# A head norm inverted on 8 partitions, a wait moved, and dummy products at a seam

## What was changed

The squares' sum is taken with a 128x8 matrix per chunk, so that it lies on 8 partitions (a head each) by 256 tokens. Root, bound and inversion act on 8x256. Four products with an 8x128 matrix then spread the inverse to 128 partitions in PSUM, placed after the sixth gate product, and VectorE multiplies `kk` with PSUM directly. TensorE takes the sum before the LoRA gate's products, and its wait for the squares moves with it; VectorE inverts ahead of `logprev`. The wait for `bonus_done` goes from ahead of `products(0)` to ahead of the first gate product behind `products(1)`. At the seam, 8 and 5 dummy products are added before and behind the transposes. GpSimd builds the two new constant matrices.

```diff
@@ -2239,10 +2239,12 @@
                     last = pe.matmul(out_ps[0][32 * j:32 * j + 32, :], ones[:, 0:32], acc[:, j * 512:(j + 1) * 512],
                                      start=True, stop=True)
                 last.then_inc(sem("rows2_psum"), 1)
+                keep_busy(pe, out_ps[1], 8)
                 pe.wait_ge(sem("rows2_out"), 2)
                 for c in range(4):
                     last = pe.transpose(out_ps[1][:, c * P:(c + 1) * P], rows2[:, c * P:(c + 1) * P], ident[:, :])
                 last.then_inc(sem("modc_psum"), 1)
+                keep_busy(pe, out_ps[0], 5)
 
             def pairs_scalar(act):
                 def take(half, count):
...
@@ -2382,9 +2384,9 @@
             "k_act": ("k_sq", "k_root"),
             "turn_psum": ("lat_psum", "q_psum", "k_psum", "oa_psum"),
             "turn_out": ("latT_done", "latT_done", "qT_done", "qT_done", "qT_done", "qT_done", "kT_done", "kT_done", "kT_done", "kT_done", "oa_out"),
-            "prep_psum": ("w_psum", "a_psum", "gate_psum", "kk_psum", "tok_psum", "bonus_psum", "tok_psum", "tok_psum", "tok_psum"),
-            "prep_act": ("tanh", "sgl", "wa_out", "wa_out", "wa_out", "wa_out", "wa_out", "wa_out", "wa_out", "wa_out", "gate_out", "kk_root", "tok_out", "eP", "eN", "ePrev", "tok_out", "tok_out", "tok_out"),
-            "prep_vec": ("kk_sq", "logdecay", "logprev", "rk_done", "tilde", "tilde", "tilde", "r_tilde", "bonus_done"),
+            "prep_psum": ("w_psum", "a_psum", "kk_psum", "gate_psum", "tok_psum", "kk_wide", "bonus_psum", "tok_psum", "tok_psum", "tok_psum"),
+            "prep_act": ("tanh", "sgl", "wa_out", "wa_out", "wa_out", "wa_out", "wa_out", "wa_out", "wa_out", "wa_out", "kk_root", "gate_out", "tok_out", "eP", "eN", "ePrev", "tok_out", "tok_out", "tok_out"),
+            "prep_vec": ("kk_sq", "logdecay", "kk_recip", "logprev", "rk_done", "tilde", "tilde", "tilde", "r_tilde", "bonus_done"),
         }
 
         def at(event, n=1):
...
@@ -2543,6 +2545,9 @@
         M_INCL, M_STRICT, M_BOTH = pos_t[:, 0:P], pos_t[:, P:2 * P], pos_t[:, 0:2 * P]
         M_16, M_OFF = mask_t[:, 0:P], mask_t[:, P:2 * P]
         eye2 = gate_t[:, 0:64]
+        head_of = gate_t[:, 136:168]
+        of_head = tmp[0:8, 3584:4096]
+        kk_norm = tmp[0:8, 3072:3328]
         chunk_of = gate_t[:, P:P + 4]
 
         if True:
...
@@ -2599,6 +2604,14 @@
                                           pattern=[[-32, 4]], channel_multiplier=1))
                 p_step(pool.affine_select(out=chunk_of, in_=chunk_of, compare_op=ALU.is_gt, fill=0.0, base=32,
                                           pattern=[[32, 4]], channel_multiplier=-1))
+                p_step(pool.memset(head_of, 0.0))
+                pool.memset(head_of[0:64, 0:32:10], 1.0)
+                p_step(pool.memset(head_of[64:128, 1:32:10], 1.0))
+                p_step(pool.memset(of_head, 1.0))
+                p_step(pool.affine_select(out=of_head, in_=of_head, compare_op=ALU.is_ge, fill=0.0, base=0,
+                                          pattern=[[1, 512]], channel_multiplier=-64))
+                p_step(pool.affine_select(out=of_head, in_=of_head, compare_op=ALU.is_gt, fill=0.0, base=64,
+                                          pattern=[[-1, 512]], channel_multiplier=64))
                 pool.wait_ge(sem("pj_shift"), 4)
                 pool.memset(lora[:, 1024:1536], 0.0).then_inc(sem("lora_zero"), 1)
 
...
@@ -3016,6 +3029,8 @@
         assert NB_ALL + 32 <= P
         EXPM = math.exp(-0.5)
 
+        KK_WIDE_AT = (0, 6)
+
         if True:
             def prepare_pool(pool):
 
...
@@ -3033,6 +3048,11 @@
                                        mixed[64:128, 12, :], start=True, stop=True)
                 last_w.then_inc(sem("prep_psum"), 1)
                 last_a.then_inc(sem("prep_psum"), 1)
+                pe.wait_ge(sem("prep_vec"), at("kk_sq", 1))
+                for c in range(4):
+                    last = pe.matmul(ps[6][0:8, 0:S], head_of[:, 8 * c:8 * c + 8], t2_[:, c * S:(c + 1) * S],
+                                     start=(c == 0), stop=(c == 3))
+                last.then_inc(sem("prep_psum"), 1)
                 pe.wait_ge(sem("prep_act"), at("sgl", 1))
                 pe.wait_ge(sem("turn_out"), at("oa_out", 1))
                 for c in range(4):
@@ -3041,11 +3061,6 @@
                                          lora[:, 512 * (k + 1) + c * P:512 * (k + 1) + (c + 1) * P], sgl[:, k, :],
                                          start=(k == 0), stop=(k == 1))
                 last.then_inc(sem("prep_psum"), 1)
-                pe.wait_ge(sem("prep_vec"), at("kk_sq", 1))
-                for n in range(2):
-                    last = pe.matmul(ps[6 + n][:, :], headones[:, :], t2_[:, n * 512:(n + 1) * 512], start=True, stop=True)
-                last.then_inc(sem("prep_psum"), 1)
-
                 pe.wait_ge(sem("prep_act"), at("wa_out", 8))
 
                 def turn(w, src, banks, name):
@@ -3058,12 +3073,17 @@
                 p2_ready(pe, GATE0)
                 for m in range(4):
                     for c in range(KC):
+                        if (m, c) == KK_WIDE_AT:
+                            pe.wait_ge(sem("prep_vec"), at("kk_recip", 1))
+                            for i in range(4):
+                                last = pe.matmul(ps[6 + i // 2][:, (i % 2) * S:(i % 2 + 1) * S], of_head[:, i * P:(i + 1) * P],
+                                                 kk_norm, start=True, stop=True)
+                            last.then_inc(sem("prep_psum"), 1)
                         last = pe.matmul(ps[2 + m // 2][:, (m % 2) * S:(m % 2 + 1) * S], p2(GATE0)[:, c, m * P:(m + 1) * P],
                                          hT[:, c, :], start=(c == 0), stop=(c == KC - 1))
                     if m % 2:
                         last.then_inc(sem("side_gate"), 1)
                 pe.wait_ge(sem("prep_vec"), at("rk_done", 1))
-                pe.wait_ge(sem("prep_act"), at("kk_root", 1))
                 for n in range(2):
                     last = pe.matmul(ps[6 + n][:, :], headones[:, :], t2_[:, n * 512:(n + 1) * 512], start=True, stop=True)
                 last.then_inc(sem("prep_psum"), 1)
...
@@ -3090,13 +3110,11 @@
                 for c in range(4):
                     act.activation(ch4(aa)[:, c, :], ps[2 + c // 2][:, (c % 2) * S:(c % 2 + 1) * S], ACT.Sigmoid,
                                    bias=colB("rwkv_a0_2", c)).then_inc(sem("prep_act"), 1)
+                act.wait_ge(sem("prep_psum"), at("kk_psum", 1))
+                act.activation(kk_norm, ps[6][0:8, 0:S], ACT.Sqrt).then_inc(sem("prep_act"), 1)
                 act.wait_ge(sem("prep_psum"), at("gate_psum", 1))
                 for n in range(2):
                     last = act.activation(gg[:, n * 512:(n + 1) * 512], ps[4 + n][:, :], ACT.Copy)
-                last.then_inc(sem("prep_act"), 1)
-                act.wait_ge(sem("prep_psum"), at("kk_psum", 1))
-                for n in range(2):
-                    last = act.activation(bonus[:, n * 512:(n + 1) * 512], ps[6 + n][:, :], ACT.Sqrt)
                 last.then_inc(sem("prep_act"), 1)
                 act.wait_ge(sem("prep_psum"), at("tok_psum", 1))
 
...
@@ -3133,6 +3151,9 @@
                 v_step(v.tensor_scalar(ePrev, ePrev, -EXPM, None, ALU.mult))
                 v.wait_ge(sem("scan_mask"), 1)
                 v.tensor_tensor_scan(LL, t1, ePrev, 0.0, ALU.mult, ALU.add).then_inc(sem("prep_vec"), 1)
+                v.wait_ge(sem("prep_act"), at("kk_root", 1))
+                v_step(v.tensor_scalar(kk_norm, kk_norm, 1e-12, None, ALU.max))
+                v.reciprocal(kk_norm, kk_norm).then_inc(sem("prep_vec"), 1)
                 v.wait_ge(sem("prep_vec"), at("logdecay", 1))
                 v.tensor_tensor(ePrev, LL, ePrev, ALU.subtract).then_inc(sem("prep_vec"), 1)
 
@@ -3143,10 +3164,11 @@
                 v_step(ins)
                 v_step(v.tensor_tensor(k_, k_, ch4(t1), ALU.mult))
 
-                v.wait_ge(sem("prep_act"), at("kk_root", 1))
-                v_step(v.tensor_scalar(bonus, bonus, 1e-12, None, ALU.max))
-                v_step(v.reciprocal(bonus, bonus))
-                v_step(v.tensor_tensor(kk, kk, bonus, ALU.mult))
+                v.wait_ge(sem("prep_psum"), at("kk_wide", 1))
+                for n in range(2):
+                    ks = kk[:, n * 512:(n + 1) * 512]
+                    ins = v.tensor_tensor(ks, ks, ps[6 + n][:, :], ALU.mult)
+                v_step(ins)
                 for c in range(4):
                     ins = v.scalar_tensor_tensor(ch4(t2_)[:, c, :], k_[:, c, :], colB("rwkv_r_k_2", c), r_[:, c, :],
                                                  ALU.mult, ALU.mult)
...
@@ -3260,6 +3282,8 @@
                     m = 4 + i
                     if m % 4 == 0:
                         p2_ready(pe, GATE0 + m // 4)
+                    if i == 0:
+                        pe.wait_ge(sem("prep_vec"), at("bonus_done", 1))
                     if i >= 2:
```

(1 more changed line is left out.)

## The computation

```python
# _rwkv7_time_mix, the part that prepares the scan (B = 1, S = 256, H = 8, N = 64)
r, k, v, wl, al, gl = split(mixed)
w = -softplus(-(w0 + tanh(wl) @ w2)) - 0.5
decay = exp(-exp(w))
a = sigmoid(a0 + al @ a2)
g = sigmoid(gl) @ g2
kk = heads(k * k_k)
kk = kk / maximum(sqrt(sum(kk * kk, axis=-1, keepdims=True)), 1e-12)
k = k * (1.0 + (a - 1.0) * k_a)
...
bonus = (sum(r_h * k_h * r_k, axis=-1, keepdims=True) * v_h)
return (y + bonus) * g
```

## Baseline

| | |
|---|---|
| Time, median of 3 runs | 1211.94 us (1207.97 to 1213.38) |
| Time of the profiled execution | 1209.35 us |
| Its span | 1207.6 us |
| Mean granted TensorE clock | 0.927 |
| TensorE busy | 996.9 us (83%) |
| VectorE busy | 439.5 us (36%) |
| ScalarE busy | 237.9 us (20%) |
| GpSimd busy | 41.6 us (3%) |
| Chain that ended last | PE 53%, DMA 35%, DVE 6% |
| DMA | 405.73 MB, mean 336 GB/s |

### Its profile

One profiled execution on the slowest core, in us unless ns is written; L12 is line 12 of the kernel. 1 busy time (PEld: TensorE's weight loads), 2 busy tenths in 40 slices (PEclk: granted clock), 3 DMA queues, 4 the chain that ended last, 5 costly groups with the idle time before them and its releaser, 6 DMA issues.

```text
span 1207.6 us, 15161 instructions
## 1 busy us (share of the span) xinstructions
PE 996.9 (83%) x6045; PEld 560.8 (46%) x6045; DVE 439.5 (36%) x1056; ACT 237.9 (20%) x591; POOL 41.6 (3%) x95
## 2 busy tenths in 40 slices
PE   6999999999999999999999999977464646464748
PEld 3578655444444447776788765523121212121213
DVE  1479756222221169967824553401010110101011
ACT  2233412111111232246212101311010101010101
POOL 0000100000000010100103200000000000000000
PEclk9999999999999999998999999989786878787878
DMA  9985998999999999323041359899999999999997
GB/s 344 356 318 210 386 347 357 395 425 429 428 427 430 406 366 410 118 101 140 1 130 62 120 199 421 311 429 421 425 421 428 419 429 420 428 421 427 422 425 288
DMA packets 80238, 405.73 MB, mean 336 GB/s; under 512 B 15833, under 2 KB 23318, under 8 KB 58552
## 3 DMA queue, kind: packets, MB, share of 16 engines
q1 hardware_dynamic: 80184, 404.99, 83.4%
HBM read 402.74 MB, written 2.23 MB: 335 GB/s over the span
## 4 chain that ended last, share of the span: by engine, by line
PE 53%; DMA 35%; DVE 6%; issue 2%; SPq 2%; ACT 1%; POOL 0%; DVEq 0%; ACTq 0%
DMA side<-in_expert_w_down 10%; DMA side<-in_expert_w_up 9%; DMA side<-in_expert_w_gate 7%; DMA ring<-in_expert_w_gate 7%; PE ps L2158 7%; PE ps L1710 5%; PE ps L947 4%; PE ps L2426 4%; PE ps L3266 3%; PE ps L2166 2%; PE ps L3751 2%; PE ps L1376 2%; PE ps L2147 2%; PE ps L1768 1%; PE ps L977 1%
## 5 line engine op out<-in xcount | busy, mean ns | idle before, releaser
L1710 PE MATMUL ps<-ring,hT_sb 128*32 128x512 f32 x672 | 127.8, 729 | 158.7 <-DMA ring<-in_expert_w_gate 53.6
L1710 PEld LDWEIGHTS ps<-ring,hT_sb 128*32 128x32 f32 x672 | 32.7, 131 | 248.2 <-issue 248.2
L2158 PE MATMUL ps<-ring,hT_sb 128*64 128x512 f32 x448 | 113.2, 595 | 0.3 <-DMA ring<-in_expert_w_gate 0.2
L1860 DVE TENSOR_TENSOR tmp<-ps,tmp 128x512 f32<-128x512 f32 x8 | 5.5, 692 | 187.7 <-ACT tmp L1848 187.7
L1710 PE MATMUL ps<-side,hT_sb 128*32 128x512 f32 x224 | 65.5, 750 | 0.0
L947 PE MATMUL ps<-hT_sb,ring 128*128 128x256 f32 x256 | 60.0, 385 | 2.3 <-DVE hT_sb L474 2.3
L2158 PEld LDWEIGHTS ps<-ring,hT_sb 128*64 128x64 f32 x448 | 35.3, 137 | 51.9 <-issue 51.8
L1834 ACT ACTIVATE hT_sb<-ps,modc 128x128 f32<-128x128 f32 x64 | 24.1, 457 | 168.2 <-PE ps L1681 168.2
L2166 PE MATMUL ps<-ring,tmp 128*64 128x512 f32 x256 | 56.7, 595 | 0.0
L947 PEld LDWEIGHTS ps<-hT_sb,ring 128*128 128x128 f32 x256 | 47.0, 190 | 13.0 <-issue 5.7
L2426 PE MATMUL ps<-hT_sb,ring 128*128 128x256 f32 x224 | 51.5, 383 | 0.0
(11 more groups left out here) (584 smaller groups left out, 1587.6 us busy)
## 6 DMA issues: line engine op xcount, KB each, us to landing
ring<-in_expert_w_gate SPq DMA_DIRECT2D x12, 4096.0 KB, 20.6
ring<-in_expert_w_down SPq DMA_DIRECT2D x22, 2048.0 KB, 18.1
ring<-in_expert_w_up SPq DMA_DIRECT2D x11, 4096.0 KB, 31.7
ring<-in_expert_w_up SPq DMA_DIRECT2D x18, 2048.0 KB, 16.1
ring<-in_expert_w_down SPq DMA_DIRECT2D x7, 4096.0 KB, 20.2
ring<-in_expert_w_gate SPq DMA_DIRECT2D x12, 2048.0 KB, 18.8
side<-in_ada_w SPq DMA_DIRECT2D x18, 1024.0 KB, 6.5
ring<-in_w_in SPq DMA_DIRECT2D x8, 2048.0 KB, 9.9
```

What stands on the lines that cost most here:

```text
L1710: last = pe.matmul(bank[es, :], xg[:, c, es], w[e][:, c, :], start=(c == 0), stop=(c == KC - 1))
L2158: last = pe.matmul(bank[e * SLOTS:(e + 1) * SLOTS, :], xg[:, c, e * SLOTS:(e + 1) * SLOTS], dst(e, j, par)[:, c, :], start=(c == 0), stop= ...
```

## On the chip

About level: a run takes 0.29% more time than it did.

The changed kernel takes 1212.83 us (median of 20 runs, 1208.56 to 1216.36), the kernel before 1209.35 us (20 runs, 1205.69 to 1214.38). The ratio is 1.0029, with a 95% interval of 1.0017 to 1.0041: the change costs about 3.5 us. The profiled execution spans 1209.7 us against 1207.6.

What follows compares the result with a forecast made beforehand. With TensorE almost without slack in the preparing stage and the seam waiting for modulation weights, the stage gives 0 to 0.5 us and the seam 0.5, about 0.7 us gained: 1211.2 us, range 1207.5 to 1214.5.

Steps and rivals of the forecast that it cites:

- Which engine bounds the stage: Preparing stage: TensorE had almost no slack; the change puts VectorE some 5 us ahead, which becomes idle time.
- The price of the four spreading products: Inside the preparing stage's gates: TensorE gets four spreading products of 0.22 us, 0.9 us.
- The early sum: Before the LoRA gate: TensorE waits for squares (end 559.04); sum saved about equals early sum plus idle time.
- The moved bonus wait: Scan products: products(0) starts at about 583.8, not 584.37; products(1) waits for ScalarE's sixth copy, ends about 586.3, as before.
- The seam: At the seam: dummies keep full clock where it was 0.79 for 8 us, worth up to 1.7 us; 0.5 counted.
- The way to a slower time that I named: Preparing stage: TensorE's new idle time ahead of the sum keeps its clock down; 14 us at 0.79 costs 3.7 us.

## Looking back

### Why the prediction was wrong

I forecast 1211.2 us, a gain of 0.7 us. Measured over 20 runs each, the changed kernel takes 1212.83 us and the kernel before 1209.35, a ratio of 1.0029 (1.0017 to 1.0041): a loss of 3.5 us. That 1212.83 lies inside the range of 1207.5 to 1214.5 is in part luck, since the range was laid around a time of the kernel before of 1211.94, the median of its first three runs; the sign was wrong.

**The main cause is the new norm's work and waiting on TensorE, the engine that bounds the preparing stage.** With the norm alone put back, and dummies and moved wait kept, the kernel took 1209.03 us against 1212.61 for the changed kernel timed beside it: 3.6 us. This was measured with the dummies in both kernels. Without them, the norm and the moved wait took 1211.21 us and the moved wait alone 1209.34: 1.9 us, less than those runs can resolve.

- **Which engine bounds the stage: right.** I said that VectorE's 5 us would become idle time because TensorE had almost no slack. VectorE's reciprocal fell from 6.55 to 1.74 us (I had estimated 1.6), its busy time from 439.5 to 434.5 us, and VectorE then waited 4.05 us for the bonus sum. The Trainium skill, in "VectorE: DVE Perf Modes", in the part on the fixed hardware budget, says that the reciprocal is an iterative divide with a repeat count of 8. The trace agrees in kind: 6.55 us for 128x1024 where a multiplication by a constant of the same size took 0.69.
- **The price of the four spreading products: the step that failed.** I took 0.22 us for each, 0.9 us for all, from 13.98 us for what I read as 64 gate products. The loop in the source makes 32 (4 times 8), and 64 is the count of their records: a float32 product leaves two matmul records in these traces. The account of the kernel ahead of the prediction has the same wrong 64. The four products left 8 records and took 1.99 us. From the first gate product to the first `inner` product the changed kernel needs 69.2 us, and 67.1 with the norm put back, so the spreading passes to the end of that stretch whole. Made twice, it took 3.71 us, and the program 4.1 us more, of which 1.7 are the spreading; the trace shows a lower clock beside it.
- **The early sum: under-sized too.** I counted the wait for the squares and the new sum of squares together at about the price of the sum that they replace, with 0.2 us left over. At 0.22 us a product the new sum's four would take 0.9 us, and the old sum 1.88; in fact both take the same (1.89 and 1.88 us). So the whole wait came on top: 1.30 us in one profile of the changed kernel, 2.09 in another, and 0.42 without the dummies, where half clock had held TensorE up already. With the sum put back behind the LoRA gate's products the wait was gone, the stretch ahead of the gates fell from 7.9 to 6.7 us, and nothing later waited for the inversion. The two terms are 3.4 us with the first profile's wait and 4.2 with the second's, where I had 1.1.
- **The moved bonus wait: right.** I had the second group of scan products held by ScalarE's sixth copy, and it was, for 0.32 us. Alone, the move shortened the stretch from the first gate product to the first `inner` product from 68.25 to 67.09 us. Against the kernel before, the stretch ahead of the gates grew by 1.5 us in the first profile of the changed kernel and by 2.3 in the second; the norm added 2.1 behind the first gate product, and the moved wait took 1.2 away. I carried the shift on unevenly, by 0.2 to 0.3 us, which decides nothing: gates 1.1 us later but transposes 0.8, and the sixth copy at 585.3 where 1.1 us behind 584.02 is 585.1. The balance is 2.4 us in the first pair of profiles and 3.2 with the second; the timings say 2.1 to 5.0.
- **The seam: the gain was lost, but for another reason.** I expected the dummies to be worth 1.7 us and left 0.5 of it, because the next block's weights would be waited for. In the changed kernel's profile they weren't the limit: the transfer on the chain started 1.74 us sooner, and 1.70 us of lead were left when TensorE resumed behind it, at 468.25 us. What took the lead back was TensorE's clock. Behind a wait of 2.9 us it ran at 0.57 to 0.58 at 468 to 472 us, where it had stood at 1.00 before, and 16 records took 4.97 us and not 3.65. That isn't so every time: in the kernel with the sum put back and in the one that spreads twice, both with the dummies, the clock was 1.00 at 468 to 474 us, fell to 0.66 and 0.69 at 530 to 535 us, and the last transposes ahead of the stage came no sooner either (557.5 and 554.1 us, against 553.6 before). And with the bonus wait moved alone, where the clock behind the seam was 1.00 without dummies, the transfer took 10.51 us and not 9.70, so the weights can take a part. The dummies alone timed at 0.9998 (0.9981 to 1.0015).
- **The way to a slower time that I named** was that new idle time keeps the clock down in this stage. Neither profile of the changed kernel shows it; with the spreading made twice, behind a wait of 2.09 us, the clock was 0.54 to 0.61 at 560 to 564 us. The loss doesn't need it.

What stays open: the change without the dummies timed at 1.0000 (0.9984 to 1.0016), although its stretch from the gates to `inner` was 69.2 us too. Its trace, with the short wait of 0.42 us, gives 1.7 us, which that interval still holds. The changed kernel's loss of 3.5 us was thus measured only with norm and dummies together, and of it the traces account for 2.4 to 3.2. Whether the dummies, by bringing TensorE sooner to the sum, make that wait longer in most executions wasn't settled: from the start of the last transposes ahead of the stage to the last LoRA product TensorE needed 2.6 us in two of the six profiles with dummies and 4.3 to 4.7 in the other four, and 4.3 to 5.1 in the three without. One profile for each kernel can't say how often.

### What to carry to other kernels

Ahead of shortening an operation, find which engine would end first without it: here VectorE's path was 5 us shorter after the change, TensorE's was over 3 us longer, and before it TensorE had waited only 0.19 us for VectorE's last result to transpose and 1.51 us for the bonus. Of that last wait the moved wait alone, with the long reciprocal in place, left 0.27 us. Price a new product by rows of products with known count in the source, not by instruction records, of which one product may leave two. And a producer's result that is asked for earlier costs the asking engine a wait, if what stood there before was work that did not need it.

### What the runs showed of the hardware

The same instructions, in the same order, met another clock from profile to profile. The two profiles of the changed kernel are within 0.3 us of each other at 505 us, and the last transposes ahead of the preparing stage start at 553.5 us in one and 557.1 in the other; the clock between 530 and 535 us was 1.00 in one and 0.66 in the other. The windows, the first kernel's line first:

```profile
530.00:535.00 5.00, 4.56 (x25) 3.78 (x26) 4.75 (x13) 1.84 (x7) 0.00 (x0) 1.00 0.78 296
```

```profile
530.00:535.00 5.00, 4.56 (x18) 3.75 (x17) 4.70 (x13) 1.50 (x6) 0.00 (x0) 0.66 0.82 313
```

In the windows of these traces the granted clock reads 1.00, 0.50 (at 470 to 472 us with the dummies alone) or something between, which fits two levels, 2.4 and 1.2 GHz, and a change inside the window. The Trainium skill, "TensorE: Matmul & The Clock Gate", Part 1, says that the gate's activity window is free-running, so that the point of a step depends on where in it the work falls. The traces agree as far as they go: the seam's two waits of 1.15 and 0.80 us were followed by 0.60 at 434 to 438 us in the kernel before and by 1.00 in a kernel with the same code up to there.

One low stretch costs 1 to 2 us, which is the size of every part of this change: the same records took 4.97 us and not 3.65, 4.81 and not 3.72, 13.18 and not 11.49. The clock also fell with no wait of TensorE ahead of it: in the kernel that spreads twice, right behind 3.71 us of products on 8 rows, it was 0.52 at 574 to 576 us. Behind 1.99 us of the same products it stayed at 1.00 in the changed kernel's two profiles. Whether the few rows are the reason wasn't tried.
